# Attention outputs computed already turned: values as the stationary operand in two column halves of TensorE, denominators turned in place of outputs

**Trace summary.** The page is one execution under the profiler, slowest core; times in us unless marked ns, Lnnn a source line. Parts: engine busy times, 40 slices in busy tenths (PEclk is TensorE's granted clock), DMA queues, the critical chain, the costliest instruction groups (busy, mean ns, idle before and its releaser), DMA issues.

```text
span 1538.7 us, 21907 instructions
## 1 busy us (share of the span) xinstructions
PE 1500.0 (97%) x8346; PEld 1286.5 (84%) x8346; DVE 1201.2 (78%) x986; ACT 965.0 (63%) x801; POOL 113.8 (7%) x64
## 2 busy tenths in 40 slices
PE   6999999999999989999999999999999999999996
PEld 6999999889998868888888888888888888888885
DVE  7877677664445678888888888888888888888886
ACT  4444444454343657777777777777777777777775
POOL 1332232100000000000000000000000000000000
PEclk9999999999999999999999999999999999999999
DMA  9644334265456388999999899899899999999980
GB/s 376 211 137 138 138 137 138 85 197 188 169 191 247 137 328 342 378 357 399 353 363 404 341 367 400 349 354 403 347 377 380 359 369 376 364 378 359 395 324 29
DMA packets 66862, 449.40 MB, mean 292 GB/s; under 512 B 7648, under 2 KB 9440, under 8 KB 14448
## 3 DMA queue, kind: packets, MB, share of 16 engines
q1 hardware_dynamic: 63264, 439.84, 74.2%
q0 software_dynamic: 3392, 8.69, 2.2%
q10 hardware_dynamic: 144, 0.02, 0.0%
HBM read 440.65 MB, written 7.86 MB: 291 GB/s over the span
## 4 chain that ended last, share of the span: by engine, by line
PE 93%; DVE 3%; DMA 1%; ACT 1%; issue 1%; SPq 0%; DVEq 0%; ACTq 0%
PE bank L376 29%; PE bank L377 29%; PE bank L378 29%; PE bank L1360 2%; PE bank L1513 2%; DVE w_lo L328 1%; DMA raw<-in_units 1%; PE bank L1347 1%; PE bank L1337 1%; DVE rot L890 1%; PE bank L1522 0%; ACT w_hi L323 0%; PE bank L1380 0%; PE bank L1444 0%; PE bank L1472 0%
## 5 line engine op out<-in xcount | busy, mean ns | idle before, releaser
L328 DVE TENSOR_TENSOR w_lo<-raw,w_hi 128x2048 fp32r<-128x2048 f32 x201 | 460.7, 2294 | 154.7 <-ACT w_hi L323 153.3
L323 ACT ACTIVATE w_hi<-raw 128x2048 fp32r<-128x2048 f32 x201 | 384.7, 1915 | 152.1 <-PE bank L378 140.9
L376 PE MATMUL bank<-w_hi,xg_hi 128*128 128x512 f32 x896 | 359.2, 401 | 0.0
L377 PE MATMUL bank<-w_lo,xg_hi 128*128 128x512 f32 x896 | 354.7, 396 | 0.0
L378 PE MATMUL bank<-w_hi,xg_lo 128*128 128x512 f32 x896 | 354.5, 396 | 0.0
L328 DVE TENSOR_TENSOR w_lo<-raw_late,w_hi 128x2048 fp32r<-128x2048 f32 x95 | 217.8, 2292 | 45.9 <-ACT w_hi L323 44.7
L328 DVE TENSOR_TENSOR w_lo<-raw_more,w_hi 128x2048 fp32r<-128x2048 f32 x96 | 219.8, 2290 | 26.2 <-ACT w_hi L323 25.8
L323 ACT ACTIVATE w_hi<-raw_more 128x2048 fp32r<-128x2048 f32 x96 | 184.6, 1923 | 55.7 <-PE bank L378 55.7
L323 ACT ACTIVATE w_hi<-raw_late 128x2048 fp32r<-128x2048 f32 x95 | 182.2, 1918 | 34.1 <-PE bank L378 34.1
L378 PEld LDWEIGHTS bank<-w_hi,xg_lo 128*128 128x128 f32 x896 | 168.5, 188 | 41.0
L376 PEld LDWEIGHTS bank<-w_hi,xg_hi 128*128 128x128 f32 x896 | 168.7, 188 | 38.7
(11 more groups left out here) (200 smaller groups left out, 1898.5 us busy)
## 6 DMA issues: line engine op xcount, KB each, us to landing
raw<-in_expert_units SPq DMA_DIRECT2D x128, 1024.0 KB, 5.4
raw_more<-in_expert_units SPq DMA_DIRECT2D x96, 1024.0 KB, 5.5
raw_late<-in_expert_units SPq DMA_DIRECT2D x96, 1024.0 KB, 4.9
raw<-in_units SPq DMA_DIRECT2D x73, 1024.0 KB, 4.9
hn<-in_expert_units SPq DMA_DIRECT2D x16, 1024.0 KB, 6.8
qkT<-in_xT SPq DMA_DIRECT2D x2, 512.0 KB, 4.7
raw<-in_units SPq DMA_DIRECT2D x2, 512.0 KB, 7.0
x<-in_x SPq DMA_DIRECT2D x1, 1024.0 KB, 9.2
```

Source lines behind the costliest of these rows:

```text
L323: nc.scalar.activation(w_hi[:, u % SPLIT, :], where, ACT.Copy).then_inc(hi_ready, 1)
L328: nc.vector.tensor_tensor(w_lo[:, u % SPLIT, :], home(u, i)[0], w_hi[:, u % SPLIT, :].bitcast(F32), ALU.subtract).then_inc(lo_ready, 1)
L376: nc.tensor.matmul(bank, hi, w[0], start=start, stop=False)
L377: nc.tensor.matmul(bank, hi, w[1], start=False, stop=False)
```

**Old kernel.**

| what | value |
|---|---|
| median time | 1540.76 us |
| the profiled execution's own time | 1540.58 us |
| its span | 1538.7 us |
| PE busy | 1500.0 us (97%) |
| PEld busy | 1286.5 us (84%) |
| DVE busy | 1201.2 us (78%) |
| ACT busy | 965.0 us (63%) |
| share of PE in the chain that ended last | 93% |

**Computes.**

```python
for g in range(N_GROUPS):
    q = apply_rope(qkv[:, :, g, 0], cos, sin) * (HEAD_DIM ** -0.5)
    k = apply_rope(qkv[:, :, g, 1], cos, sin)
    v = qkv[:, :, g, 2]
    o, lse = dilated_window_attention(q, k, v, DILATIONS[g], WINDOWS[g] // DILATIONS[g])
    outs.append(o); lses.append(lse)
wts = jax.nn.softmax(jnp.stack(lses, axis=0), axis=0)
o = jnp.sum(wts[..., None] * jnp.stack(outs, axis=0), axis=0)
return o.reshape(B, S, D) @ w_o
```

**Change tried.** In "values" the 64 columns of v become the stationary operand, one head for each column half of the array (output partitions 0 to 63 and 64 to 127), and 128 columns of eT move. The two heads alternate for each block of keys. The result has the head's columns on the partitions and the queries along the free axis, the layout that the output projection reads, so "turn out" has no transposes left: ScalarE and VectorE split the product from SBUF. The reciprocals of the denominators, which have the queries on the partitions, are spread over 64 columns for each head by VectorE, transposed by TensorE once in each step, and copied back to SBUF by VectorE before the multiplication.

```diff
+        spread, rinv_T = diag[:, 0, :], diag[:, 1, :]
+        out_T = hn[:, :, :].rearrange("p t d -> p (t d)")
...
             def output_halves(c):
-                act.wait_ge(o_turned, c + 1)
-                nc.scalar.activation(a_hi[:, c * 512:(c + 1) * 512], ps[2][:, :], ACT.Copy).then_inc(a_hi_ready, 1)
+                cols = slice(c * 512, (c + 1) * 512)
+                act.wait_ge(o_ready, 4 * (c + 1))
+                nc.scalar.activation(a_hi[:, cols], out_T[:, cols], ACT.Copy).then_inc(a_hi_ready, 1)
...
-                nc.vector.tensor_tensor(a_lo[:, cols], ps[2][:, :], a_hi[:, cols].bitcast(F32), ALU.subtract)\
+                nc.vector.tensor_tensor(a_lo[:, cols], out_T[:, cols], a_hi[:, cols].bitcast(F32), ALU.subtract)\
...
                 elif kind == "values":
                     c, pair, t = pair_of(n)
-                    at = (c * QH + 2 * pair) * HD
+                    at = (2 * c + pair) * SEQ + t * P
+                    dve.wait_ge(rinv_turned, n + 1)
+                    nc.vector.tensor_copy(rinv_T, ps[2][:, 0:P]).then_inc(rinv_T_ready, 1)
+                    dve.wait_ge(rinv_T_ready, n + 1)
+                    dve.wait_ge(pv_ready, n + 1)
+                    nc.vector.tensor_tensor(out_T[:, at:at + P], ps[7][:, 0:P], rinv_T, ALU.mult)\
+                        .then_inc(o_ready, 1)
+                elif kind == "turn":
                     dve.wait_ge(exp_ready, 2 * n + 2)
                     nc.vector.reciprocal(softs[:, n % 2, 3, :], softs[:, n % 2, 2, :]).then_inc(rinv_ready, 1)
                     dve.wait_ge(rinv_ready, n + 1)
-                    dve.wait_ge(pv_ready, n + 1)
-                    nc.vector.tensor_tensor(hn[:, t, at:at + 2 * HD].rearrange("p (a n) -> p a n", a=2),
-                                            ps[7][:, 0:2 * HD].rearrange("p (a n) -> p a n", a=2),
-                                            softs[:, n % 2, 3, :].unsqueeze(2).to_broadcast([P, 2, HD]), ALU.mult)\
-                        .then_inc(o_ready, 1)
+                    nc.vector.tensor_copy(spread.rearrange("p (a n) -> p a n", a=2),
+                                          softs[:, n % 2, 3, :].unsqueeze(2).to_broadcast([P, 2, HD])).then_inc(rinv_spread, 1)
...
-            def turn_output(c):
-
-                if c:
-                    pe.wait_ge(a_lo_ready, KD + c)
-                for k in range(2):
-                    for t in range(TT):
-                        last = nc.tensor.transpose(ps[2][:, k * SEQ + t * P:k * SEQ + (t + 1) * P],
-                                                   hn[:, t, (2 * c + k) * P:(2 * c + k + 1) * P], ident[:, :])
-                last.then_inc(o_turned, 1)
-
...
-                    for side in range(2):
-                        pe.wait_ge(eT_ready, 2 * n + side + 1)
-                        col = (2 * pair + side) * HD
-                        for k, (g, kt) in enumerate(((0, 0), (0, 1), (1, t), (2, t))):
-                            last = nc.tensor.matmul(ps[7][:, side * HD:(side + 1) * HD], eT[:, side, k * P:(k + 1) * P],
-                                                    v_sb[:, c % 2, g, kt, col:col + HD], start=k == 0, stop=k == 3)
+                    pe.wait_ge(rinv_spread, n + 1)
+                    nc.tensor.transpose(ps[2][:, 0:P], spread, ident[:, :]).then_inc(rinv_turned, 1)
+                    pe.wait_ge(eT_ready, 2 * n + 2)
+                    for k, (g, kt) in enumerate(((0, 0), (0, 1), (1, t), (2, t))):
+                        for side in range(2):
+                            col = (2 * pair + side) * HD
+                            last = nc.tensor.matmul(ps[7][side * HD:(side + 1) * HD, 0:P],
+                                                    v_sb[:, c % 2, g, kt, col:col + HD],
+                                                    eT[:, side, k * P:(k + 1) * P], start=k == 0, stop=k == 3)
                     last.then_inc(pv_ready, 1)
-                elif kind == "turn out":
-                    pe.wait_ge(o_ready, 4 * (n + 1))
-                    turn_output(n)
```

More of the change, by code:

```diff
@@ L263, in program @@
         eT_tr, eT_ready, pv_ready = sem("eT_tr"), sem("eT_ready"), sem("pv_ready")
-        rinv_ready, o_ready = sem("rinv_ready"), sem("o_ready")
-        o_turned, piece_ready, wo_added = sem("o_turned"), sem("piece_ready"), sem("wo_added")
+        rinv_ready, rinv_spread, o_ready = sem("rinv_ready"), sem("rinv_spread"), sem("o_ready")
+        rinv_turned, rinv_T_ready = sem("rinv_turned"), sem("rinv_T_ready")
+        piece_ready, wo_added = sem("piece_ready"), sem("wo_added")
         router_ready = sem("router_ready")
```

**Forecast.** TensorE was taken to bound the stretches between projection units. Values at 1.08 us plus 0.2 for a change of shape, against 1.73, save 0.45 in each of 16 steps, 7.2 us: 1534 us, range 1526 to 1542.

**Outcome.** The edit hardly moved the run time (-0.27%).

The kernel with the change took 1537.1 us (median of 8 runs, 1535.61 to 1538.05), beside 1541.14 us before in the same rounds. The ratio is 0.9973, with a 95% interval of 0.9962 to 0.9983: faster by 4.0 us. The profiled execution took 1537.13 us with a span of 1535.3 us.

What follows compares the result with a forecast made beforehand.

Steps and rivals of the forecast that it cites:

- TensorE sets the pace among the projection units: Between projection units: TensorE busy 29.14 to 30.00 of 30 us, VectorE some 22; time taken from TensorE should reach the end.
- The values step falls from 1.73 to 1.08 us: Each of 16 values steps: column halves overlap as the scores' halves do, 1.08 us instead of 1.73.
- 0.2 us a step for one more change of shape: Each of 16 values steps: one more change of the array's shape costs 0.2 us, making 1.28 against 1.73.
- The transposes cancel, four at 0.46 us against sixteen at 0.11: On TensorE: four blocks of four transposes go, 0.46 us each; 16 single ones come, 0.11 each.
- VectorE's spread and copy fit between the units: Each step adds a spread and a copy on VectorE; between units that fits, with some 22 of 30 us used.
- The last four steps give back about 0.5 us: Last four attention steps, where TensorE was said to await exponentials (2.4 us): longer route to the product may lose about 0.5.
- the wait of 0.3 us for the split of the first one: After the first turned output: TensorE's detour through the splits on ScalarE and VectorE, 0.60 on ScalarE, may shorten by some tenths.
- The other side: no overlap, 1544 us: Values steps: halves do not overlap, 1.73 us plus 0.2 a step, kernel about 1544 us; slower was given 0.15.

**Why the prediction was right in direction and too high in the gain.**

The forecast was 1534 us, 7.2 us less than before; measured were 1537.1, 4.0 less. The main cause of the gain is that the two heads' matmuls run side by side in the column halves of TensorE: sixteen records take 1.02 us where they took 1.73. In one half they take 1.89 us and the kernel 1549.1; in two halves without alternating they take 1.51 us and the kernel 1543.95 (one run each). The main cause of the shortfall is the turning of the denominators: with it left out the kernel took 1530.05 us. Two errors also stand against each other, so that the total owes something to luck: the values saved 3.3 us more than forecast, and waits for the spread and late exponentials took 6.7 us that the sum did not have.

- **TensorE sets the pace among the projection units** (the products of q, k and v with one weight unit each, between which twelve of the sixteen attention steps lie). Right before the change, but only barely. After it the chain of waits goes through VectorE there in most steps (ten weight splits of VectorE lie in it from 75 to 265 us where three did), and TensorE is busy 28.9 to 29.3 of 30 us instead of 29.1 to 30.
- **The values step falls from 1.73 to 1.08 us.** Right, a little better: 1.02. The scores in row halves were a good measure for column halves. From start to start the sixteen steps fell by 12.0 us in all. The prediction took the 128-column stationary operand to set the old pitch. The Trainium skill, page "TensorE: Matmul & The Clock Gate", section on LDWEIGHTS, has the load time go with the columns of the stationary operand, columns divided by 1.2 in ns, which is 107 for 128 (an estimate by that rule). The trace agrees with it: the old records stand 112 ns apart, and a weight load's record went from 192 to 137 ns, 55 less, where 64 columns fewer make 53 by the rule. But with both heads in one half, 64 stationary and 128 moving columns, the records still came only every 109 ns; there the load is not what holds them.
- **0.2 us a step for one more change of shape.** Mis-sized. Ahead of the values it is 0.09 us: with the denominators left out the step starts 0.21 us behind the unit's last matmul, and before the change it was 0.12. Behind the values it is about 0.12 us from start to start, and in six steps only, as the other ten run into the scores, which had a change of shape anyway. Together 2.2 us instead of 3.2.
- **The transposes cancel, four at 0.46 us against sixteen at 0.11.** Nearly right. The single transpose delays the values by 0.22 us (starts at 86.94 and 87.16), 3.5 us in sixteen steps; 0.09 of it is the change of shape just named, so 0.13 a step are the transpose's own, 2.0 us in all, against 1.7 that went.
- **VectorE's spread and copy fit between the units.** This is the step that failed. The forecast counted VectorE's busy share, 22 of 30 us, and not its order: in a step it must rotate the unit's product (3.5 us), split the next weights (2.3 us) and only then spread the reciprocals, which TensorE needs when its next unit of some 6 us is done. The spread was also not a short instruction everywhere. It took 1.12 in nine of sixteen steps, since it stands until GpSimd's addition ends, which itself stood behind the split; in the seven steps in which no addition ran it took 0.23. TensorE waited 0.60 us in three steps of the twelve among the units and 1.04 us in one behind them. With the spread reading its second operand from PSUM it took 0.29 us in all steps, and the kernel 1535.2 us against 1537.2 in the same rounds. The Trainium skill, page "SBUF — State Buffer", section "SBUF: two separate sides", states such an exclusive lock on a pair of ports that VectorE and GpSimd share: a GpSimd operation on the one side, a VectorE operation in a two-port mode on the other, or one with two SBUF inputs against a GpSimd operation that reads SBUF; whichever starts first holds the pair for the whole instruction, and the other one stands. The traces agree: additions that take 1.30 us where they start first last 3.39 behind a split of 2.29. The exponentials, too, came late among the units: the steps in which TensorE turns them took 2.9 us longer than before, waits included. This was not the denominators' doing, as it was 2.9 us as well with them left out; a shorter step of TensorE simply waits more for masks and exponentials, and the prediction had no term for it there.
- **The last four steps give back about 0.5 us.** The reason given was a misreading: the five waits for exponentials before the change (2.4 us) lie at 81, 150 and 218 us, all among the units and none in the last four steps. There the turns took no longer after the change. What TensorE did wait for was the spread, 1.04 us in one step, where it stands behind a split of 2.28 us in VectorE's queue. Yet the stretch from the scores of the thirteenth step to the last transposes fell from 41.63 to 39.42 us: its four values steps brought 2.7 us, three of the four turned outputs left it (1.2), and the wait of 0.3 us for the split of the first one went, as forecast. More than half of the gain lies in these four steps.
- **The other side: no overlap, 1544 us.** The price of the step was right, 1.93 us forecast and 1.89 measured with both heads in one half. The kernel's was too low, 1549.1 us measured, as the transposes of the reciprocals and the waits for the spread come on top there too (7.5 us of TensorE's time), and that kernel has one more product on VectorE in each step.

The books on TensorE, from the starts of its records between the first scores and the last transposes of x, as differences from the kernel before in us:

| what | the change | spread from PSUM | denominators left out |
|---|---|---|---|
| the sixteen values steps | -11.95 | -11.95 | -11.95 |
| transposes of the outputs | -1.69 | -1.69 | -1.69 |
| wait for the split of the first turned output | -0.34 | -0.34 | -0.26 |
| transposes of the reciprocals and change of shape ahead of the values | +3.49 | +3.26 | +1.44 |
| waits for the spread | +3.79 | +1.38 | 0 |
| turns of the exponentials, with their waits | +2.90 | +3.96 | +2.88 |
| sum | -3.80 | -5.38 | -9.58 |
| the whole stretch | -3.83 | -5.48 | -9.57 |

The waits for the spread are 2.8 us of idle time and 1.0 us by which the transpose starts late while the matmul ahead of it still counts as busy. Against the forecast of 7.2 us this reads: the values with their changes of shape brought 10.5 us, 3.3 more than forecast; 3.8 were lost to waits for the spread, 2.9 to the turns and 0.3 to the transposes, all of which the sum of the forecast had at nothing; and 0.3 came from the split's wait. So even with the waits for the spread gone the turns would eat part of it: of the 2.4 us that the spread from PSUM saved there, the turns took 1.1 back.

**What to carry to other kernels.**

Two products with 64 output rows can share TensorE in its two column halves, and for the full overlap neighbours in the queue had to alternate between the halves; check the pitch of the records, here 64 ns on average, against 94 head by head and 118 in one half. Before an instruction is put on an engine with idle time, look for the moment at which its result is wanted and for what stands ahead of it in that engine's queue; a share of 75% busy says nothing of that. A small VectorE operation with all its operands in SBUF, beside additions on GpSimd, took four to five times its time here; an operand in PSUM avoided it. And once TensorE's steps get shorter, look at what it waits for next: here the exponentials.

**What the runs showed of the hardware that was not expected.**

GpSimd's addition of 128x512 takes 3.39 us when it starts just behind one of VectorE's weight splits, also in the kernel before. In one of the 24 it starts first, and then it takes 1.30 us and the split stands instead: 2.89 us where it takes 2.29, in the kernel before.

```profile
31.95 1.30 POOL L482 TENSOR_TENSOR qkT<-roped,rot 128x512 f32<-128x512 f32 x1 [2.45 <-DVE rot L890]
```

```profile
32.50 2.89 DVE L328 TENSOR_TENSOR w_lo<-raw,w_hi 128x2048 fp32r<-128x2048 f32 x1 [0.63 <-ACT w_hi L323]
```

So it was the order of the starts that decided which engine stood. A small operation of VectorE behind the split then pays for the addition, 1.12 us instead of 0.23.

With equal matmuls, the order alone moved a values step from 1.02 to 1.51 us.

The part behind the attention took 1223.2 to 1226.6 us although no kernel changes it, and two traces of the same kernel differ by 1.8 us there. The spread lies where the router and the first expert begin. Two rows show the change itself, in its first and its second trace, in the same stretch:

```profile
545.00:555.00 10.00, 10.00 (x36) 7.98 (x37) 2.44 (x2) 3.85 (x3) 0.00 (x0) 0.78 0.95 403
```

```profile
545.00:555.00 10.00, 8.78 (x32) 7.14 (x33) 3.11 (x12) 3.87 (x5) 0.00 (x0) 0.74 0.90 378
```

The granted clock is below full speed there: for part of the stretch TensorE runs at the lower of its two levels, 1.2 GHz. In the first of the two traces its matmuls with 512 columns stand 0.43 us apart up to 549 us and 0.23 us behind, after the engine had been idle for 6.04 us. The clock is lowered already from 525 us on (0.66 and 0.74 from 525 to 535, 0.71 and 0.50 from 535 to 545 us, where TensorE was busy for 3.96 and 6.20 of 10 us), and by an amount that differs from execution to execution. Differences of one or two microseconds in the whole time are therefore better read from the stretch that a change touches.
